# Context projection beside a router: three chunks for six, the rest in the second block

## The edit

CTX_ORDER names three chunks (5, 6, 9) and no longer six. Six units for twelve: none in front of the norm's sums, one behind them, one in front of the gather, four behind it. In the second block, the halves of chunks 10, 7 and 8 take the matmul over x and context at once (512 columns), and ScalarE reads the context's part from PSUM. The three other buffers of `more` are no longer loaded for the context, and the experts' stream does not wait for them.

```diff
-CTX_ORDER = [5, 6, 9, 10, 7, 8]
+CTX_ORDER = [5, 6, 9]
...
                     for n in range(2 * RING):
-                        if n >= RING:
+                        if RING <= n < RING + len(CTX_ORDER):
                             sp.wait_ge(ctx_fed.handle, n - RING + 1)
...
-            if l == 1:
-                beside()
             f = mods[:, 2 * l + 1, :]
             return norm(xT[:, :, :], hT[:, :, 0:S], V(f"norm_ffn{l}"), f[:, 0:8], f[:, 8:16], at=0,
                         beside=beside if l == 1 else None)
...
-                for n in range(RING):
+                for n in range(len(CTX_ORDER)):
                     at = FIRST_AT + MOE1_CH + IN2_ORDER.index(CTX_ORDER[n])
                     a.dma_start(more[:, n, :], stream_in[at]).then_inc(more_in[n].handle, 16)
...
-        ctx_units = [(c, half) for c in range(RING) for half in range(2)]
+        held_in = [late[:, 512 * n:512 * n + 512] for n in range(len(CTX_ORDER))]
+        ctx_units = [(c, half) for c in range(len(CTX_ORDER)) for half in range(2)]
...
-                                out = b2[b][:, f if half is None else 0, :]
-                                last = mm(out, w[:, k, f * 128:f * 128 + 128], hT[:, k, 0:S],
+                                if half is None:
+                                    out, cols = b2[b][:, f, :], S
+                                elif n in CTX_ORDER:
+                                    out, cols = b2[b][:, 0, :], S
+                                else:
+                                    out, cols = bank[b][:, :], 2 * S
+                                last = mm(out, w[:, k, f * 128:f * 128 + 128], hT[:, k, 0:cols],
                                           start=k == 0, stop=k == KD - 1)
...
                             act(ZX[:, 2 * n + half, :], b2[b][:, 0, :], func)
-                            a.wait_ge(ctx_held.handle, RING)
-                            src = held_in[CTX_ORDER.index(n)][:, half * S:half * S + S]
+                            src = b2[b][:, 1, :]
+                            if n in CTX_ORDER:
+                                a.wait_ge(ctx_held.handle, len(CTX_ORDER))
+                                src = held_in[CTX_ORDER.index(n)][:, half * S:half * S + S]
                             last = act(ZC[:, 2 * n + half - 10, :], src, func)
```

More of the change, by code:

```diff
@@ L1834, in context_root @@
             ctx_sums.append(act_done.all())
-        held_in = ([late[:, 512 * n:512 * n + 512] for n in range(4)]
-                   + [rope[:, :, :].rearrange("p a b -> p (a b)"),
-                      const[:, CONST_AT["upp"][0]:CONST_AT["upp"][0] + 512]])
-        ctx_units = [(c, half) for c in range(RING) for half in range(2)]
+        held_in = [late[:, 512 * n:512 * n + 512] for n in range(len(CTX_ORDER))]
+        ctx_units = [(c, half) for c in range(len(CTX_ORDER)) for half in range(2)]
         def context_units(pe, count):
@@ L1859, in context_out @@
         def context_out(a):
-            for c in range(RING):
+            for c in range(len(CTX_ORDER)):
                 a.wait_ge(ctx_fed.handle, c + 1)
@@ L2464, in chunk @@
                     if n >= RING:
-                        pe.wait_ge(more_in[n - RING].handle, (i + 2) * 16)
+                        pe.wait_ge(more_in[n - RING].handle, (i + 1 + (n - RING < len(CTX_ORDER))) * 16)
                         return more[:, n - RING, :]
@@ L2590, in _ @@
                 pe.wait_ge(xg_at.handle, at["xg"] + 4)
-                pe.wait_ge(ctx_held.handle, RING)
+                pe.wait_ge(ctx_held.handle, len(CTX_ORDER))
             @block.scalar
@@ L2596, in _ @@
                 context_out(a)
-            overflow(P, 2, NB, stream_at, flag_at[0], gate, 2, again_in[0], True)
+            overflow(P, 2, NB, stream_at, flag_at[0], gate, 1, again_in[0], True)
             @block.scalar
@@ L2792, in chunk @@
                     if n >= RING:
-                        pe.wait_ge(more_in[n - RING].handle, (p + (BLOCKS_1 + 2)) * 16)
+                        pe.wait_ge(more_in[n - RING].handle, (p + (BLOCKS_1 + 1 + (n - RING < len(CTX_ORDER)))) * 16)
                         return more[:, n - RING, :]
@@ L2888, in _ @@
                 gathered_out(a, 0)
-            overflow(P, 2, 1, stream_at, flag_at[0], gate, BLOCKS_1 + 2, again_in[1])
+            overflow(P, 2, 1, stream_at, flag_at[0], gate, BLOCKS_1 + 1, again_in[1])
             @block.vector
@@ L2956, in _ @@
                     for n in range(RING):
-                        a.wait_ge(more_in[n].handle, 16 * times)
+                        a.wait_ge(more_in[n].handle, 16 * (times + (n < len(CTX_ORDER))))
                     with a.Fori(0, R) as e:
```

## The computation

```python
        hx = modulate(rmsnorm_2(x, norm1_g[layer]), mod_x[0], mod_x[1])
        hc = modulate(rmsnorm_2(ctx, norm1_g[layer]), mod_c[0], mod_c[1])
        zx = hx @ w_in[layer]
        zc = hc @ w_in[layer]
        q_c, v_c, g_c, dirs_c = hgrn2_inputs(zc[..., hg_lo:hg_hi], lower_bounds[layer])
        s_f, s_b, o_c = hgrn2_bidir(q_c, v_c, dirs_c, s_zero, s_zero)
```

## Baseline

| | |
|---|---|
| time, median of 3 runs | 2497.94 us (2494.57 to 2498.05) |
| profiled execution | 2498.74 us, span 2497.0 us |
| TensorE matmuls busy | 2293.0 us (92%) |
| VectorE, ScalarE busy | 548.5 us (22%), 425.0 us (17%) |
| moved by DMA | 666.59 MB, mean 267 GB/s |
| chain that ended last | PE 80%, DMA 7%, DVE 6%, ACT 3%, issue 3% |

### Its profile

One profiled execution on the slowest core, in us unless ns is written; L12 is line 12 of the kernel. 1 busy time (PEld: TensorE's weight loads), 2 busy tenths in 40 slices (PEclk: granted clock), 3 DMA queues, 4 the chain that ended last, 5 costly groups with the idle time before them and its releaser, 6 DMA issues.

```text
span 2497.0 us, 47861 instructions
## 1 busy us (share of the span) xinstructions
PE 2293.0 (92%) x20696; PEld 1523.1 (61%) x20697; DVE 548.5 (22%) x1191; ACT 425.0 (17%) x827; POOL 35.0 (1%) x28
## 2 busy tenths in 40 slices
PE   7999889999999889899989989999997887768998
PEld 5787767888778768654454444445445675554444
DVE  2234221000241523200010010000004336531222
ACT  2123111000232212211111011010002143211001
POOL 0001100000000200000000000000000000000000
PEclk8999889999999989999999999999999998889999
DMA  8335443444333545599999999999995124457996
GB/s 350 134 119 192 182 186 118 152 153 152 134 118 135 204 171 219 220 369 422 421 409 421 422 409 421 422 421 419 422 422 228 68 85 169 151 203 317 422 422 276
DMA packets 93803, 666.59 MB, mean 267 GB/s; under 512 B 10208, under 2 KB 12640, under 8 KB 13408
## 3 DMA queue, kind: packets, MB, share of 16 engines
q1 hardware_dynamic: 88704, 642.82, 64.5%
q10 hardware_dynamic: 4960, 21.66, 2.2%
HBM read 663.39 MB, written 1.05 MB: 266 GB/s over the span
## 4 chain that ended last, share of the span: by engine, by line
PE 80%; DMA 7%; DVE 6%; ACT 3%; issue 3%; SPq 0%; DVEq 0%; ACTq 0%
PE bank L447 78%; DMA arena<-stream_dram 7%; DVE arena L3654 1%; DVE arena L746 0%; DMA hT<-pos_dram 0%; PE bank L2519 0%; DVE arena L3598 0%; DVE xT L861 0%; ACT arena L2559 0%; PE bank L1186 0%; ACT L841 0%; ACT arena L838 0%; PE bank L1745 0%; ACT arena L841 0%; DVE arena L3625 0%
## 5 line engine op out<-in xcount | busy, mean ns | idle before, releaser
L447 PE MATMUL bank<-arena 64*64 64x64 f32 (+9 forms) x9712 | 778.1, 377 | 49.2 <-DVE arena L3654 13.0
L447 PEld LDWEIGHTS bank<-arena 128*32 128x32 f32 (+5 forms) x9712 | 468.2, 136 | 372.0 <-issue 286.2
L447 PE MATMUL bank<-hT,ring 128*128 128x256 f32 x2432 | 551.4, 388 | 19.6 <-ACT hT L771 10.7
L447 PEld LDWEIGHTS bank<-hT,ring 128*128 128x128 f32 x2432 | 471.8, 195 | 91.8 <-issue 25.4
L447 PE MATMUL bank<-ring,arena 128*32 128x128 f32 (+4 forms) x5776 | 471.5, 449 | 36.0 <-issue 27.1
L447 PEld LDWEIGHTS bank<-ring,arena 128*32 128x32 f32 (+2 forms) x5776 | 213.2, 113 | 293.1 <-issue 286.8
L447 PE MATMUL bank<-arena,ring 128*128 128x256 f32 (+3 forms) x944 | 206.5, 380 | 1.7 <-issue 1.7
L447 PEld LDWEIGHTS bank<-arena,ring 128*128 128x128 f32 (+3 forms) x944 | 171.5, 184 | 34.0 <-issue 4.6
L2568 DVE TENSOR_TENSOR arena<-arena,bank 128x512 f32<-128x512 f32 x28 | 19.2, 687 | 675.1 <-PE bank L447 675.1
L447 PE MATMUL bank<-ring,hT 128*32 128x512 f32 x576 | 81.7, 670 | 21.0 <-ACT hT L662 13.2
L447 PE MATMUL bank<-arena,const 128*128 128x256 f32 (+4 forms) x240 | 69.0, 441 | 34.6 <-ACT arena L722 11.1
(11 more groups left out here) (394 smaller groups left out, 1141.9 us busy)
## 6 DMA issues: line engine op xcount, KB each, us to landing
ring<-stream_dram SPq DMA_DIRECT2D x402, 1024.0 KB, 10.2
arena<-stream_dram SPq DMA_DIRECT2D x210, 1024.0 KB, 17.5
arena<-stream_dram ACTq DMA_DIRECT2D x12, 1024.0 KB, 11.0
arena<-late_dram ACTq DMA_DIRECT2D x1, 2432.0 KB, 8.1
const<-const_dram ACTq DMA_DIRECT2D x1, 1656.0 KB, 12.0
xT<-x_dram ACTq DMA_DIRECT2D x1, 1024.0 KB, 15.1
hT<-ctx_dram ACTq DMA_DIRECT2D x1, 1024.0 KB, 5.8
hT<-late_dram ACTq DMA_DIRECT2D x1, 1024.0 KB, 7.3
```

The source lines that it names most:

```text
L447: return nc.tensor.matmul(out, lhsT, rhs, start=start, stop=stop)
```

## Measured

The edit hardly moved the run time (-0.42%).

The changed kernel takes 2484.59 us (median of 5 runs, 2480.40 to 2488.95) against 2497.94 us (2491.13 to 2502.18, 5 runs beside it). The ratio is 0.9958 with a 95% interval of 0.9941 to 0.9976, so 6 to 15 us less. The prediction said 2495 us and a range of 2489 to 2501 us, with the greatest chance (0.56) on a change within 0.2%: the direction was the likelier of its two sides, the size was far too small.

The account below looks back on a forecast made before the run. TensorE was taken as the limit around the first router until the weight stream runs, then the stream, with TensorE's projection counting in the second block; 19.1 - 17.0 + 1 = 3 us less, 2495 us, 8 in 10 between 2489 and 2501 us.

Parts of the forecast that it names:

- the likelier of its two sides: Whole kernel: faster by over 0.2% had chance 0.32, slower by over 0.2% had 0.12.
- 19.1 us of gain around the router: First mixture of experts: with fewer units around its router, the stage ends 19.1 us earlier.
- 17.0 us of cost in the second block: Second block: six half units take 512 columns for 256; 5 x 3.45 - 0.2 = 17.0 us given back.
- 1 us from the clock: Second block, gap ahead of 2045.39: with less idle time the clock may not dip, worth about 1 us.
- Two places count: Only the stretch around the first mixture's router and the second block's input projection, both on TensorE, were taken to matter.
- Five units fewer behind the gather: First router: four units remain of nine, so TensorE reaches the experts 5 x 3.47 = 17.4 us earlier.
- 1.8 us in the norm: In front of the norm's sums: one unit removed, about 1.8 us of its 3.47 come back.
- The stream loses nothing of the earlier start: First experts: the stream at 421 GB/s is the limit, yet nothing of the earlier start is lost.
- The 8.64 us of issue ahead of the first experts stay: Ahead of the first expert block: 8.64 us of issue time remain unchanged.
- The reverse case: Ahead of the first experts: issue time grows by 9 us as its DMA meets the full stream; about 2504 us.
- one half of chunk 8 hidden in a gap: Second block: only the second half of 8 fits in the 6.36 us of idle time ahead of 2045.39.

Follow-up runs that it names:

- a second set: Both kernels run again, unchanged: the kernel before measured 2494.55 us, ratio 1.000; the changed kernel measured 2484.85 us, ratio 0.9960 (0.9945 to 0.9974).

## Review

### Why the prediction was wrong

The change takes six of twelve units of context projection (a unit is the context times half a 1 MB chunk of weights) away from the router of the first mixture of experts and pays with 512-column matmuls for six half chunks in the second block. The prediction summed 19.1 us of gain around the router, 17.0 us of cost in the second block and 1 us from the clock, 3 us less in all: 2495 us. Measured were 2484.59 us against 2497.94 us, ratio 0.9958 (0.9941 to 0.9976).

The step that failed is the prediction's first: "Two places count". It left the second mixture of experts out, as if work in two stages were all that an edit moves; the range was made from the errors of those two stages.

The main cause of the measured outcome is this missing term: the entrance of the second mixture of experts is 5.9 us shorter (22.5 us in two traces before, 16.5 us in two after). TensorE jumps over a branch there and then stands idle with no wait that the profile names, 5.4 to 5.8 us before and 2.5 us after. A 16 KB packet of the DMA queue for instructions falls into this idle time in all four traces with the long wait and ahead of it in all four with the short one. With the shorter wait the clock is also whole when the first expert block starts, whose first 48 records take 10.52 us and not 13.3 to 13.5. It was shown by moving code alone: with 16 matmuls put into a branch that is never taken, the kernel before took 2491.3 us against 2496.4 us, its wait fell to 2.52 us and its entrance to 16.5 us; with 48 of them the changed kernel's wait went back to 5.40 us and its entrance to 22.4 us. So it is the place of TensorE's code, moved because 48 matmuls left the program, and neither the earlier stream nor the work. That the idle time is the fetch of that code is inferred from the packets.

Point by point:

- Five units fewer behind the gather, 17.4 us, and 1.8 us in the norm. The norm gave 1.7 us (57.4 to 55.7; a second trace before had 59.1), and the stretch from router to first experts 16.2 us (70.4 to 54.2). The wait ahead of the first experts grew by 0.5 us in that. Together 17.9 us for 19.1. Alone, with the context's part of chunks 10, 7 and 8 left out and their matmuls kept narrow, this half measured 2468.7 us against 2494.6 us, 26 us less, and 17.7 + 5.9 = 23.6 us of that is in its trace.
- The stream loses nothing of the earlier start: right, the experts took 850.6 and 851.3 us for 850.3 and 853.6.
- The 8.64 us of issue ahead of the first experts stay: near enough, 9.17 and 9.43 us. The reverse case, in which this wait grows by 9 us because its DMA meets the stream at its limit, did not come with the change: with the stream there it was 9.2 to 9.4 us. With the code moved by padding it was 14.35 us at the same stream, with a second 16 KB instruction packet in it, so how long it is hangs on where code stands; whether a full stream adds to it, no run here separates.
- The wide matmuls cost 17.0 us, with one half of chunk 8 hidden in a gap: 16.5 us in both traces and 16.6 us in the kernel that had only them.
- With less idle time in that gap the clock may not dip, worth about 1 us: it was worth 0.1 to 6.4 us. In the gap that shrank from 6.36 to 2.9 us TensorE is at the half clock behind it before and not after (8 records in 1.97 us, then 1.09 us). In the second trace after and in the one of the wide matmuls alone the dip stays away, and the stretch from there to the second router took 205.1 us for 211.4; the granted clock from convolution to second router was 0.92 of full speed in those two and 0.89 before. In the first trace after, the clock fell behind those 8 records instead, the next 32 took 8.76 us (7.07 in the second trace), and the stretch gave 0.1 us: there the dip was put off and not spared. At the second mixture's entrance before, TensorE ran at 0.50 of full speed, its lower level of 1.2 GHz, behind 5.75 us of idle time, at 0.85 in the next 5 us, and then at 1.00, 2.4 GHz, while it worked on. The Trainium skill, "TensorE: Matmul & The Clock Gate", section "What's actually happening", puts it so: the default state is the throttled one and activity releases it; these three numbers agree.

The sum as it should have been: 17.9 - 16.5 = 1.4 us from the two stages, 5.9 us at the second entrance, 0.1 to 6.4 us from the clock: 7.4 to 13.7 us less, against 13.4 us (6 to 15) measured first and 9.7 us (6 to 14) in a second set. The first pair of traces differs by 14.7 us, of which 7.9 us lie ahead of anything that was changed, where two traces of one kernel differ by 5.9 us as well.

What stays open: how exactly the position within the instructions' packets sets the wait. The padding by 48 matmuls put the changed kernel's code behind the branch back to nearly the position of the kernel before, and it got three longer waits in the first mixture that the kernel before has not, about 5 us each, with two 16 KB instruction packets in each where the unpadded changed kernel has one. The jump ahead of the padding stood elsewhere than in the kernel before; whether that is the reason was not tried.

### What to carry to other kernels

Work removed from an unrolled stage moves all code behind it, and each jump that follows may wait more or less for its code, here by 3 us with 3 more for the clock behind it; so read every idle time of kind "issue" that ends at a loop's entrance, and keep several us of range for them. Before an order of stages is called better by a few us, run it once with padding in a branch that is never taken: padding alone moved one kernel here by -5 us and the other by +17 to +19 us. A filler moved from one place where TensorE is the limit to another earns almost nothing by itself (1.4 us here); what it earned beside that came from gaps in which it kept the clock up, 0.1 to 6.4 us.

### What was not expected of the hardware

- The idle time behind a jump comes in steps: 2.5 or 5.4 to 5.95 us at the second mixture, 6.2 to 6.6 or 11.4 to 11.6 us between pairs of experts, 8.3 to 9.4 or 14.35 us at the first. At the second mixture and between pairs the longer one has one 16 KB instruction packet more in it, 1 for 0 and 2 for 1. In the two kernels that were traced twice the second mixture's wait repeated within about 0.3 us.
- With the long wait at that place (5.4 to 5.95 us), the first block of the second mixture starts at the half clock, and with the one of 2.5 us it doesn't: 13.2 to 13.5 us for 48 records, or 10.52 us in all four traces with the short wait.
- A stretch of 940 us with the same code differs by up to 12 us between traces of these kernels (931.1 to 943.4 us), about as much as the whole effect that was measured (13.4 and 9.7 us).
